# A two-layer mixer and expert kernel: attention weights turned two steps behind their logits, another order on two engines, and output projection pieces in other banks

## What was changed

The group pipeline gets a lag of two steps between a group's logits and the turning of its weights, a third LP buffer, and one step more. The hidden product of the compressed attention (hid) moves from ahead of the groups into step 0. The fillers are placed anew, and wP01, wP10 and wP11 (parts of the output projection) get banks other than 7, and the uses behind the groups are given out anew. On ScalarE the two sigmoids of the convolution come later, and it takes over the evacuation of T0c1. On VectorE the evacuation of params comes earlier and the multiplication by the convolution's sigmoid later.

The fillers, banks and buffers:

```diff
 N_GROUPS_ATT = 9
-FILLERS = [[["qA"], [], []],
-           [["qB"], ["kB"], []],
-           [["comp"], [], []],
-           [["kcT"], ["clog"], []],
-           [["yB"], [], ["cPT"]],
+LAG = 2
+FILLERS = [[["hid"], ["qA"], []],
+           [["qB"], [], []],
+           [["kB"], ["comp"], []],
+           [[], [], ["yB"]],
+           [["kcT"], [], ["clog"]],
+           [[], [], ["cPT"]],
            [["cO0"], ["cO1"], []],
...
            [[], [], ["wP11"]]]
-assert len(FILLERS) == N_GROUPS_ATT + 2
+N_STEPS = N_GROUPS_ATT + LAG + 1
+FILLER_BANK = {"hid": 6, "wP01": 2, "wP10": 3, "wP11": 0}
+assert len(FILLERS) == N_STEPS
 
...
     uses = []
-    for s in range(N_GROUPS_ATT + 2):
+    for s in range(N_STEPS):
         if s < N_GROUPS_ATT:
             uses += [(f"LA{s}", 2 * (s % 2)), (f"LB{s}", 2 * (s % 2) + 1)]
-        uses += [(f, 7) for f in FILLERS[s][0]]
-        if 1 <= s <= N_GROUPS_ATT:
-            uses += [(f"PA{s - 1}", 4), (f"PB{s - 1}", 5)]
-        uses += [(f, 7) for f in FILLERS[s][1]]
-        if s >= 2:
-            uses += [(f"O{s - 2}", 6)]
-        uses += [(f, 7) for f in FILLERS[s][2]]
+        uses += [(f, FILLER_BANK.get(f, 7)) for f in FILLERS[s][0]]
+        if 0 <= s - LAG < N_GROUPS_ATT:
+            uses += [(f"PA{s - LAG}", 4), (f"PB{s - LAG}", 5)]
+        uses += [(f, FILLER_BANK.get(f, 7)) for f in FILLERS[s][1]]
+        if s > LAG:
+            uses += [(f"O{s - LAG - 1}", 6)]
+        uses += [(f, FILLER_BANK.get(f, 7)) for f in FILLERS[s][2]]
     return uses
...
          "SS0", "SS1", "SS2", "SS3", "T1ac1", "num0", "num1", "mq0", "mq1", "mq2", "mk0", "mk1", "mk2",
-         "cmp0", "cmp1", "T1b", "hid"]):
+         "cmp0", "cmp1", "T1b"]):
     BANK_USES.append((_n, (4 + _i) % 8))
 BANK_USES += group_uses()
-BANK_USES += [("yA0", 0), ("yA1", 1)] + [("wo00", 4), ("wo01", 5), ("wo10", 6), ("wo11", 7)]
+BANK_USES += [("yA0", 1), ("yA1", 4), ("wo00", 5), ("wo01", 6), ("wo10", 7), ("wo11", 2)]
 BANK_USES += [(f"nT{i}", i) for i in range(4)] + [("rout", 4), ("rank", 5)]
...
         moe_at = at[0]
-        LP = [carve(768, start=xT_at), carve(768, start=xT_at + 768)]
+        LP = [carve(768, start=xT_at), carve(768, start=xT_at + 768), carve(768, start=ARENA)]
         proj = carve(CH, PROJ)
```

TensorE:

```diff
                 fill(m, "T1b")
-                for s in range(2):
-                    pe.wait_ge(*is_evacuated(lay, f"cmp{s}"))
-                pe.wait_ge(*is_evacuated(lay, "params"))
-                pe.wait_ge(cmp_landed, (lay + 1) * 32)
-                free("hid")
-                for j in range(16):
-                    for s in range(2):
-                        rhs = cmp_x[:, s, :, 2 * j:2 * j + CMP_S * (NCMP - 1) + 1:CMP_S]
-                        m = pe.matmul(bank("hid")[HD * s:HD * (s + 1), 0:3 * NCMP], w_cmp1[:, s, j, :], rhs,
-                                      start=(j == 0), stop=(j == 15))
-                fill(m, "hid")
-
-
                 def turn_q(use, i, at0):
...
                 def filler(use):
-                    if use == "qA":
+                    if use == "hid":
+                        for s in range(2):
+                            pe.wait_ge(*is_evacuated(lay, f"cmp{s}"))
+                        pe.wait_ge(*is_evacuated(lay, "params"))
+                        pe.wait_ge(cmp_landed, (lay + 1) * 32)
+                        free(use)
+                        for j in range(16):
+                            for s in range(2):
+                                rhs = cmp_x[:, s, :, 2 * j:2 * j + CMP_S * (NCMP - 1) + 1:CMP_S]
+                                m = pe.matmul(bank("hid")[HD * s:HD * (s + 1), 0:3 * NCMP], w_cmp1[:, s, j, :], rhs,
+                                              start=(j == 0), stop=(j == 15))
+                    elif use == "qA":
                         pe.wait_ge(q_normed.sem, q_normed.at(lay, 1))
...
                         m = pe.transpose(bank(f"PA{g}")[:, i * P:(i + 1) * P],
-                                         LP[g % 2][:, 256 + i * P:256 + (i + 1) * P], ident)
+                                         LP[g % 3][:, 256 + i * P:256 + (i + 1) * P], ident)
                     fill(m, f"PA{g}")
...
                     for i in range(2):
-                        m = pe.transpose(bank(f"PB{g}")[:, i * P:(i + 1) * P], LP[g % 2][:, i * P:(i + 1) * P], ident)
+                        m = pe.transpose(bank(f"PB{g}")[:, i * P:(i + 1) * P], LP[g % 3][:, i * P:(i + 1) * P], ident)
                     fill(m, f"PB{g}")
...
 
-                for s in range(N_GROUPS_ATT + 2):
+                for s in range(N_STEPS):
                     if s < N_GROUPS_ATT:
...
                         filler(use)
-                    if 1 <= s <= N_GROUPS_ATT:
-                        turn_weights(s - 1)
+                    if 0 <= s - LAG < N_GROUPS_ATT:
+                        turn_weights(s - LAG)
                     for use in FILLERS[s][1]:
                         filler(use)
-                    if s >= 2:
-                        weighted(s - 2)
+                    if s > LAG:
+                        weighted(s - LAG - 1)
                     for use in FILLERS[s][2]:
```

ScalarE:

```diff
                     root(st[:, 8 + 2 * i:10 + 2 * i], w, sumsc if i == 2 else None)
-                convolved(0)
                 full("T3c0")
...
                 act.activation(rowa, rowe, ACT.Ln, bias=1.0).then_inc(f_log.sem, 1)
-                convolved(1)
+                convolved(0)
                 for use in ("T3c0", "T3c1"):
...
                     evac(qc[:, c, 0:3, :], bank(f"uq{c}0")[:, 0:3 * QK].rearrange("p (h d) -> p h d", h=3), f"uq{c}0")
+                convolved(1)
                 for c in range(CH):
...
                 root(st[:, 232:244], ROPE, head_roots["mla"])
+                full("T0c1")
+                evac(proj[:, 1, 0:512], bank("T0c1"), "T0c1")
                 sigmoid(eo[:, :, :], proj[:, :, O_O:O_O + BW], eo_ready)
...
                 def early(s):
-                    if s == 0:
+                    if s == 1:
                         full("qA")
                         evac(qT[:, 0:2, :], bank("qA").rearrange("p (k n) -> p k n", k=2), "qA", scale=gqs[:, :])
-                    if s == 1:
                         act.wait_ge(hid_pre.sem, hid_pre.at(lay, 1))
                         act.activation(hid_e, hid_b, ACT.Exp, scale=-1.0).then_inc(hid_exp.sem, 1)
+                    if s == 2:
                         full("qB")
...
                     if s == 3:
-                        act.wait_ge(clog_pre.sem, clog_pre.at(lay, 1))
-                        act.activation(clog[:, :, :, :], clog[:, :, :, :], ACT.Exp).then_inc(clog_exp.sem, 1)
-                    if s == 4:
                         full("yB")
...
                             evac(yT_b[i], bank("yB")[:, i * SEQ:(i + 1) * SEQ], "yB", last=(i == 1), scale=gy[:, 3 + i:4 + i])
+                    if s == 4:
+                        act.wait_ge(clog_pre.sem, clog_pre.at(lay, 1))
+                        act.activation(clog[:, :, :, :], clog[:, :, :, :], ACT.Exp).then_inc(clog_exp.sem, 1)
+                    if s == 5:
+                        y_norm(1)
                         full("cPT")
                         evac(cPT, bank("cPT")[0:90, 0:SEQ], "cPT")
-                        y_norm(1)
-                    if s == 6:
+                    if s == 7:
                         full("yC0")
...
 
-                for g in range(N_GROUPS_ATT + 1):
+                for g in range(N_GROUPS_ATT + LAG):
                     early(g)
...
                             a = k * P if c == 0 else 256 + k * SEQ
-                            v = LP[g % 2][:, a:a + (c + 1) * P]
-                            m = act.activation(v, v, ACT.Exp, bias=st[:, 160 + 4 * (g % 2) + i:161 + 4 * (g % 2) + i],
+                            v = LP[g % 3][:, a:a + (c + 1) * P]
+                            m = act.activation(v, v, ACT.Exp, bias=st[:, 160 + 4 * (g % 3) + i:161 + 4 * (g % 3) + i],
                                                accum_out=st[:, 176 + 4 * g + i:177 + 4 * g + i])
                         m.then_inc(p_exp.sem, 1)
-                    if g >= 1:
-                        full(f"PA{g - 1}")
-                        evac(PT[(g - 1) % 2][:, 0:4, :], bank(f"PA{g - 1}").rearrange("p (i n) -> p i n", i=4),
-                             f"PA{g - 1}")
+                    if g >= LAG:
+                        full(f"PA{g - LAG}")
+                        evac(PT[(g - LAG) % 2][:, 0:4, :], bank(f"PA{g - LAG}").rearrange("p (i n) -> p i n", i=4),
+                             f"PA{g - LAG}")
                     between(g)
```

VectorE:

```diff
                 release(dve.tensor_copy(proj[:, 1, 1682:PROJ], bank("T4c1")[:, 0:360]), "T4c1")
+                full("params")
+                link(dve.tensor_copy(cols[:, 0:16], bank("params")[:, 0:16]))
+                dve.wait_ge(cmp_zero.sem, cmp_zero.at(lay, 1))
```

(59 more changed lines are left out.)

## The program it belongs to

```python
def nsa_mixer(...):                       # 6 query heads, 2 key/value heads
    ...
    hid = jax.nn.silu(jnp.einsum('bnlshd,sldf->bnshf', blk, cmp_w1))
    comp = jnp.einsum('bnshf,sfd->bnshd', hid, cmp_w2)
    ...
        lc = jnp.einsum('bhgqd,bhnd->bhgqn', qb, k_cmp).astype(f32) * scale + head_bias(dist_c)
        pc = masked_softmax(lc, dist_c >= 0)
        ...
        ls = jnp.einsum('bhgqd,bhqnd->bhgqn', qb, ks).astype(f32) * scale + bias_s
        p_s = masked_softmax(ls, mask_s[:, :, None])
        o_s = jnp.einsum('bhgqn,bhqnd->bhgqd', p_s.astype(dt), vs)
        ...
        lw = jnp.einsum('bhgqd,bhkd->bhgqk', qb, kw).astype(f32) * scale + head_bias(dist_w)
        p_w = masked_softmax(lw, mask_w)
        o_w = jnp.einsum('bhgqk,bhkd->bhgqd', p_w.astype(dt), vw)
        return gb[..., 0:1] * o_c + gb[..., 1:2] * o_s + gb[..., 2:3] * o_w

def mlstm_mixer(...):
    ...
    qk = jax.nn.silu(causal_dwconv(qk, conv_w))
    ...

def mla_mixer(...):                       # 6 heads, full causal attention
    ...
        p = masked_softmax(logits, mask)
        return jnp.einsum('bhqk,bhkd->bhqd', p.astype(dt), v)
    ...

def reference(...):
    for l in range(DEPTH):                # 2 layers, 256 tokens, width 1024, float32
        h = rms_norm(x, norm1_g[l])
        proj = h @ w_in[l]
        ...
        y = jnp.concatenate([rms_norm(y_a, nsa_out_norm[l]), y_b, rms_norm(y_c, mla_out_norm[l])], axis=-1)
        x = x + y @ w_out[l]
        x = x + hier_moe(rms_norm(x, norm2_g[l]), ...)    # 32 experts, 2 for each token
    return x
```

## Where the time went without the edit

| quantity | before |
|---|---|
| median of 3 runs | 1066.34 us (1060.44 to 1067.08) |
| profiled execution, its own time | 1061.44 us |
| profiled execution, span | 1059.6 us |
| mean granted TensorE clock | 0.932 |

### Its profile

One profiled execution on the slowest core, in us unless ns is written; L12 is line 12 of the kernel. 1 busy time (PEld: TensorE's weight loads), 2 busy tenths in 40 slices (PEclk: granted clock), 3 DMA queues, 4 the chain that ended last, 5 costly groups with the idle time before them and its releaser, 6 DMA issues.

```text
span 1059.6 us, 15077 instructions
## 1 busy us (share of the span) xinstructions
PE 903.5 (85%) x4958; PEld 521.0 (49%) x4958; DVE 295.4 (28%) x835; ACT 264.7 (25%) x700; POOL 75.2 (7%) x80
## 2 busy tenths in 40 slices
PE   4979897898998888887697988788989988888767
PEld 3644774464554444444373567545645444444323
DVE  2136654244111111112203475423431111111102
ACT  2132353121232222222202224412122222222111
POOL 0170000004000000000007100000400000000000
PEclk9989867899999999998898988789999999999899
DMA  8952200071999999997328103003469999999550
GB/s 248 350 131 80 108 14 1 0 287 71 357 367 422 422 421 422 423 379 247 120 80 228 58 23 120 1 1 148 170 262 362 422 423 422 421 422 422 212 238 40
DMA packets 64453, 247.48 MB, mean 234 GB/s; under 512 B 22537, under 2 KB 24809, under 8 KB 39060
## 3 DMA queue, kind: packets, MB, share of 16 engines
q1 hardware_dynamic: 63132, 242.45, 58.5%
q0 software_dynamic: 704, 2.77, 0.9%
q10 hardware_dynamic: 568, 1.65, 0.4%
HBM read 245.79 MB, written 2.63 MB: 234 GB/s over the span
## 4 chain that ended last, share of the span: by engine, by line
PE 54%; DMA 23%; DVE 9%; ACT 4%; issue 4%; POOL 2%; SPq 1%; ACTq 1%; DVEq 0%; POOLq 0%
DMA ring<-in_moe_w_up 23%; PE PS L1089 13%; PE PS L723 6%; PE PS L1099 5%; PE PS L959 5%; PE PS L736 3%; PE PS L1221 3%; PE PS L1079 3%; PE PS L1015 2%; PE PS L1044 2%; PE PS L989 1%; POOL arena L655 1%; PE PS L1105 1%; DVE arena L1881 1%; ACT arena L1241 1%
## 5 line engine op out<-in xcount | busy, mean ns | idle before, releaser
L1089 PE MATMUL PS<-ring,arena 128*64 128x256 f32 x2048 | 267.9, 405 | 60.6 <-DMA ring<-in_moe_w_up 49.9
L1089 PEld LDWEIGHTS PS<-ring,arena 128*64 128x64 f32 x2048 | 141.6, 139 | 187.9 <-issue 65.0
L2083 DVE COPY arena<-PS 128x512 f32 x66 | 45.7, 692 | 299.9 <-PE PS L1105 299.9
L1099 PE MATMUL PS<-ring,arena 128*64 128x512 f32 x512 | 120.7, 593 | 1.8 <-ACT arena L1462 1.8
L723 PE MATMUL PS<-ring,arena 128*128 128x512 f32 (+2 forms) x320 | 120.6, 536 | 0.0
L723 PEld LDWEIGHTS PS<-ring,arena 128*128 128x128 f32 x320 | 59.0, 199 | 55.7 <-issue 48.1
L1459 ACT ACTIVATE arena<-PS 128x128 f32<-128x128 f32 x66 | 18.3, 277 | 170.3 <-PE PS L1089 170.3
L1099 PEld LDWEIGHTS PS<-ring,arena 128*64 128x64 f32 x512 | 35.0, 135 | 50.6 <-issue 39.9
L959 PE MATMUL PS<-ring,arena 128*128 128x512 f32 x80 | 49.0, 774 | 8.8 <-DVE x L1859 8.8
L1462 ACT ACTIVATE arena<-PS 128x128 f32<-128x128 f32 x66 | 18.3, 277 | 143.2 <-PE PS L1094 143.2
L1241 ACT ACTIVATE arena<-PS 128x512 f32<-128x512 f32 (+7 forms) x60 | 30.5, 523 | 90.8 <-PE PS L998 38.3
(11 more groups left out here) (314 smaller groups left out, 908.2 us busy)
## 6 DMA issues: line engine op xcount, KB each, us to landing
ring<-in_moe_w_gate SPq DMA_DIRECT2D x64, 1024.0 KB, 12.4
ring<-in_moe_w_up SPq DMA_DIRECT2D x64, 1024.0 KB, 14.5
ring<-in_moe_w_down SPq DMA_DIRECT2D x64, 1024.0 KB, 10.8
ring<-in_w_in SPq DMA_DIRECT2D x6, 2048.0 KB, 10.8
ring<-in_w_out SPq DMA_DIRECT2D x4, 2048.0 KB, 8.4
ring<-in_w_in SPq DMA_DIRECT2D x2, 2632.0 KB, 10.5
ring<-in_w_in SPq DMA_DIRECT2D x2, 1440.0 KB, 11.7
ring<-in_nsa_cmp_w SPq DMA_DIRECT2D x4, 512.0 KB, 13.0
```

What stands on the lines that cost most here:

```text
L1089: ins = pe.matmul(PS[k * WIN:(k + 1) * WIN, u % 3, 0:FE], xw[u % 3][:, m, :], w[:, :, m, k:FE:2], start=(m == 0), stop=(m == KM - 1))
L1099: ins = pe.matmul(PS[k * WIN:(k + 1) * WIN, 4 + u % 3, :], hT[:, f, :], w[:, f, k * 512:(k + 1) * 512], start=(f == 0), stop=(f == 1))
L2083: return dve.tensor_copy(ysT[:, :, bass.ds(o, WIN)].rearrange("p (k j) n -> p k j n", k=2), PS[:, 7, :].rearrange("p (j k n) -> p k j n", ...
```

## Measured

Faster: a run takes 4.9% less time than it did.

The changed kernel takes 1011.47 us (median of 4 runs, 1003.33 to 1017.56) against 1063.39 us for the kernel before on the same chips: ratio 0.9511, interval 0.9421 to 0.9601. The forecast was 1033 us with 1018 to 1048; the kernel gained 52 us, not 33. The profiled execution took 1017.56 us (span 1015.7 us, mean granted clock 0.946). The other three runs took 1003.33, 1007.83 and 1015.11 us at 0.963, 0.961 and 0.953, so the trace shows the slowest of the four, 43.9 us under the span of before.

A forecast was written before the change was run, and what follows sets the result against it. Around both layers' groups, TensorE's in-order queue was taken to bind, with stops and low clock after them. Gains of 8.5 plus 9 us per layer, 35 us for two, take 1066 to 1031 us; stated 1033, range 1018 to 1048 (8 in 10).

The forecast's parts named there:

- both stops would go: Ahead of the groups: TensorE's waits before the gate rows (5.6 us) and the mLSTM numerators (2.9 us) should both vanish.
- the price of these stops: Ahead of the groups: removing the two waits gains 8.5 us per layer, since the chain of waits runs through them.
- its sum for the groups: In the attention groups: fewer stops and a higher clock, less new waits, net 9 us gained per layer.
- 9 for stops: In the groups: own banks and two steps of slack remove most of TensorE's about 14 us idle, say 9 us.
- 4 for the clock: In the groups: fewer stops keep TensorE's clock up in the projection matmuls and give back perhaps 4 us.
- 4 for new waits: In the groups: one more step, and single-bank PA emptied only after the newest group's exponentials, cost about 4 us.
- The forecast's way to a slower kernel (1075 us): In the groups: exponentials ahead of PA's evacuation stall TensorE every step, clock low, losses exceed gains; slower by over 1%: 0.03.

## Review

### Why the forecast had the direction and not the size

The main cause of the measured outcome, and of the miss, is the stretch ahead of the attention groups. There the kernel before had TensorE stop twice in each layer, 5.6 us ahead of the gate rows for ScalarE and 2.9 us ahead of the mLSTM numerators for VectorE, and its clock was low behind the stops. The new orders on ScalarE and VectorE took both away, and with the low clock this was worth 15.2 and 15.0 us in the two layers. The forecast said that both stops would go, and both went: no wait is left at either place.

The step that failed is the price of these stops. The forecast counted their length, 8.5 us per layer, or 17 us in all. The new orders alone, without lag or banks, gave 32 us (ratio 0.9703). Most of the missing 6.6 us per layer is the clock: behind each stop the kernel before had 0.50 of TensorE's clock, so that the projection piece behind the first stop took 9.16 us where it now takes 6.87. The mean granted clock from 60 to 120 us went from 0.86 to 1.00. This was shown directly: with dummy matmuls that fill the two stops of the kernel before, the clock behind both stayed at 1.00, the groups of the first layer began 6.0 us sooner, the same stretch of the second layer was 4.8 us shorter, and the kernel was 9.5 us faster (ratio 0.9911). Up to 1.8 us per layer of what the clock cost, the low clock in the projection piece T0c1, came and went with the stops in place and with the stops filled, so its cause is open. The forecast knew of the low clock, and put it into its sum for the groups, but not for the place where its own stops were longest.

In the groups the forecast had 9 us per layer: 9 for stops, 4 for the clock, less 4 for new waits. Lag, fillers and banks alone, with the old orders ahead of the groups, gave 23 us in two layers by the medians (ratio 0.9783), 11.5 each. By the traces it is less: 7.4 and 10.4 us in that kernel, 5.5 and 7.8 us in the changed one. So whether the net of 9 us was too low or too high is not settled; its parts came out otherwise. The stretch from the first piece of the output projection to the last gained 9.6 and 10.8 us. VectorE's addition no longer holds up bank 7, where TensorE had stood for 4.4 us. The clock gave back about the 4 us of the forecast in these pieces, though not in the steps ahead of them: the four took 24.2 us before and 19.9 us now in the first layer, and three of the four in the second layer ran in 4.35 us. With the pieces back in bank 7 the kernel took 1026.25 us, about 15 us more by the medians, so that the banks are the larger share of what the groups gain. The lag and the moved fillers brought the rest at most: 1026.25 us against 1034.34 for the new orders alone, ratios of 0.9663 and 0.9703 whose intervals overlap. The steps ahead of the pieces did not become shorter: 52.0 and 51.2 us against 47.9 and 48.2, with a mean clock of 0.65 from 109 to 160 us, where the kernel before had 0.75 from 124 to 172 us. The new waits are real, but elsewhere than was said: 2.5 us at qB, because ScalarE empties bank 7 only behind the exponentials, and hardly any at the weights' transposes, 0.3 us where TensorE had waited 2.8 us before.

So the error that the traces show lies ahead of the groups: 13 us too little there (15.1 in place of 8.5, twice). In the groups the traced execution gained 13.3 us where 18 were forecast. The Trainium skill, page "TensorE: Matmul & The Clock Gate", Part 1, says of the number of matmuls that a kernel runs at the low clock in its warm-up that it is "run-variable". Here the mean clock over a whole execution varies too: the four of the changed kernel took 1003.33 to 1017.56 us with mean clocks of 0.963 down to 0.946. Of the 52 us in the medians, the traces account for 43.9; the remaining 8 us belong to executions that no trace shows, and their place stays open.

The forecast's way to a slower kernel (1075 us), in which ScalarE's fixed order holds up the evacuation of the turned weights (PA) in every step and so keeps the clock low, did not come about: TensorE waits 0.3 us there in the first layer. The clock in the steps is low all the same.

What stays open is why TensorE has the low clock through the steps from the first logits to the first projection piece. Filling the first stop in them, the 2.5 us ahead of qB, with ten dummy matmuls did not make the kernel faster (ratio 0.9531 against 0.9511), and the low clock came about 9 us later. The same steps took 47.7 us in one kernel and 52.0 in another with the same order up to there, so part of this may differ from one execution to the next.

### What to carry to other kernels

Price a stop of TensorE by its length and by the matmuls behind it that run at the low clock: look at the granted clock in stretches of a few microseconds behind the stop, and compare the same group of matmuls with one at the high clock. To separate the two without changing the order of the work, fill the stop with dummy matmuls, and first measure how long one takes. Where fixed orders share one bank, ask which engine empties it and what stands ahead of that in its queue; banks of their own were worth about 15 us here by the medians, more than a further step of lag in the pipeline.

### What the runs showed of the hardware that was not expected

A stop of 2.9 us was followed by a granted clock of 0.50 (112 to 116 us of the kernel before), and with dummy matmuls in it, and in the longer stop 46 us ahead, the clock stayed at 1.00. A low clock also came without a stop near it: 0.65 from 84 to 88 us of the kernel before, with TensorE busy since 64.2 us. In the changed kernel the clock stayed at 0.50 for over 20 us in which TensorE was busy nearly all the time, as these stretches show:

```profile
124.00:128.00 4.00, 4.00 (x22) 3.67 (x23) 1.20 (x7) 3.09 (x11) 0.00 (x0) 0.50 0.00 0
...
140.00:144.00 4.00, 3.29 (x17) 2.24 (x17) 1.75 (x9) 3.04 (x12) 0.00 (x0) 0.50 0.00 0
144.00:148.00 4.00, 4.00 (x12) 2.69 (x12) 1.77 (x7) 2.34 (x9) 0.00 (x0) 0.50 0.00 0
...
164.00:168.00 4.00, 4.00 (x24) 2.90 (x23) 0.67 (x3) 1.05 (x3) 0.00 (x0) 1.00 0.00 0
```

The three stretches left out from 128 to 140 us have 4.00 us of busy time and 0.50 each. The clock returned to 1.00 during the first projection piece (160.76 to 165.96 us). A dummy matmul of 128x256 in float32 took 0.43 us and stands as two records in the trace.
